# Depthwise convolution on TensorE by even and odd tokens, with 256-column products

**Profile.** The page is one execution under the profiler, slowest core; times in us unless marked ns, Lnnn a source line. Parts: engine busy times, 40 slices in busy tenths (PEclk is TensorE's granted clock), DMA queues, the critical chain, the costliest instruction groups (busy, mean ns, idle before and its releaser), DMA issues.

```text
span 1923.6 us, 31445 instructions
## 1 busy us (share of the span) xinstructions
PE 1884.2 (98%) x11902; PEld 1670.3 (87%) x11902; DVE 1463.7 (76%) x2330; ACT 1021.3 (53%) x1640; POOL 194.1 (10%) x251
## 2 busy tenths in 40 slices
PE   7999999999999999999999999999999999999999
PEld 6989899888778989898898989877778779999897
DVE  8958757777779859677994876756988878769585
ACT  7625434477776526344652644454455766436252
POOL 1121000000001101000110110011111001101010
PEclk9999999999999999999999999999999999999999
DMA  7746672322136556542664654276765376647441
GB/s 251 209 125 169 141 167 73 125 67 66 56 121 177 153 150 177 153 129 87 178 180 130 174 160 121 58 167 162 165 154 132 85 216 167 168 140 187 115 124 61
DMA packets 94662, 271.18 MB, mean 141 GB/s; under 512 B 10568, under 2 KB 10824, under 8 KB 94512
## 3 DMA queue, kind: packets, MB, share of 16 engines
q1 hardware_dynamic: 63456, 201.22, 31.7%
q0 software_dynamic: 29232, 64.50, 19.7%
q10 hardware_dynamic: 1824, 3.44, 1.0%
HBM read 223.07 MB, written 2.28 MB: 117 GB/s over the span
## 4 chain that ended last, share of the span: by engine, by line
PE 81%; DVE 10%; ACT 3%; issue 3%; DMA 1%; ACTq 0%; DVEq 0%; POOL 0%; SPq 0%; POOLq 0%
PE ps_unit L797 12%; PE ps_unit L799 12%; PE ps_unit L798 12%; PE ps_y L861 5%; PE ps_y L863 5%; PE ps_y L862 5%; PE ps_s L861 4%; PE ps_s L863 4%; PE ps_s L862 4%; PE ps_t L861 3%; PE ps_t L863 3%; PE ps_t L862 3%; PE ps_s L797 1%; DVE cv L2450 1%; PE ps_s L798 1%
## 5 line engine op out<-in xcount | busy, mean ns | idle before, releaser
L1395 ACT ACTIVATE gw_hi<-gu 128x512 fp32r<-128x512 f32 (+1 forms) x400 | 319.0, 799 | 150.7 <-PE ps_s L863 69.3
L1929 DVE TENSOR_TENSOR gw_lo<-gu,gw_hi 128x512 fp32r<-128x512 f32 (+1 forms) x400 | 355.2, 902 | 51.8 <-ACT gw_hi L1395 38.7
L797 PE MATMUL ps_unit<-a_hi,w_hi 128*128 128x512 f32 x892 | 351.9, 394 | 10.3 <-DVE w_lo L1857 7.6
L798 PE MATMUL ps_unit<-a_lo,w_hi 128*128 128x512 f32 x892 | 348.1, 390 | 0.0
L799 PE MATMUL ps_unit<-a_hi,w_lo 128*128 128x512 f32 x845 | 329.4, 390 | 0.0
L1330 ACT ACTIVATE w_hi<-raw 128x1024 fp32r<-128x1024 f32 (+1 forms) x125 | 125.2, 1003 | 309.6 <-PE ps_unit L799 302.6
L797 PEld LDWEIGHTS ps_unit<-a_hi,w_hi 128*128 128x128 f32 x892 | 167.6, 188 | 51.3 <-DVE w_lo L1857 12.2
L2062 DVE TENSOR_TENSOR t<-ps_unit,half 128x512 f32<-128x512 f32 x96 | 66.3, 691 | 173.8 <-PE ps_unit L799 173.5
L798 PEld LDWEIGHTS ps_unit<-a_lo,w_hi 128*128 128x128 f32 x892 | 167.7, 188 | 32.8
L799 PEld LDWEIGHTS ps_unit<-a_hi,w_lo 128*128 128x128 f32 x845 | 158.7, 188 | 33.6
L861 PE MATMUL ps_y<-xu_hi,gw_hi 128*128 128x256 f32 x640 | 180.5, 282 | 2.3 <-ACT sqb L1399 2.3
(11 more groups left out here) (322 smaller groups left out, 4664.9 us busy)
## 6 DMA issues: line engine op xcount, KB each, us to landing
gu<-gu_stream_dram SPq DMA_DIRECT2D x176, 512.0 KB, 5.2
raw<-w_stream_dram SPq DMA_DIRECT2D x136, 512.0 KB, 3.4
gu<-gu_stream_dram SPq DMA_DIRECT2D x80, 256.0 KB, 3.1
gu<-gu_stream_dram POOLq DMA_DIRECT2D x80, 256.0 KB, 4.2
gu<-gu POOLq DMA_DIRECT2D x80, 256.0 KB, 3.3
w_lo<-raw POOLq DMA_DIRECT2D x28, 512.0 KB, 5.2
raw<-w_stream_dram SPq DMA_DIRECT2D x32, 384.0 KB, 3.2
w_lo_3rd<-raw POOLq DMA_DIRECT2D x15, 512.0 KB, 5.5
```

What stands on the lines that cost most here:

```text
L797: pe.matmul(ps, lhs_hi, rhs_hi, start=first, stop=False)
L798: pe.matmul(ps, lhs_hi, rhs_lo, start=False, stop=False)
L1395: act.activation(gw_hi[:, w, :], src, ACT.Copy).then_inc(gw_hi_done, 1)
L1929: dve.tensor_tensor(gw_lo[:, w, :], src, gw_hi[:, w, :].bitcast(F32), ALU.subtract).then_inc(gw_lo_done, 1)
```

**Old kernel.**

| | before |
|---|---|
| median of three runs | 1928.14 us |
| profiled execution, time and span | 1925.39 us, 1923.6 us |
| TensorE busy | 1884.2 us (98%) |
| VectorE busy | 1463.7 us (76%) |
| ScalarE busy | 1021.3 us (53%) |
| granted TensorE clock, mean | 0.998 |
| odd mixer's convolution units | between about 1350 and 1480 us |

**Computes.**

```python
def causal_depthwise_conv(x, w, b):              # width 31, 512 channels
    y = lax.conv_general_dilated(x, w[:, None, :], window_strides=(1,),
        padding=[(width - 1, 0)], feature_group_count=x.shape[-1], ...)
    return y + b

def odd_mixer(h, w_in, dw_w, dw_b, ln_g, ln_b, q_norm, k_norm, w_out, rel_bias):
    glu, q, k, v, qi, ki, wi = _split(h @ w_in, ODD_SPLITS)
    ca, cg = jnp.split(glu, 2, axis=-1)
    c = ca * jax.nn.sigmoid(cg)
    c = causal_depthwise_conv(c, dw_w, dw_b)
    c = jax.nn.silu(layer_norm(c, ln_g, ln_b))
    ...                                          # per-head norms of q and k
    yd = dsa_attention(q, k, v, qi, ki, wi, rel_bias)   # top 128 keys of each query, by an index score
    return jnp.concatenate([c, yd], axis=-1) @ w_out
```

**Patch.** The taps on TensorE become 15, 23, 15 and 15, in as many units as before. A block now holds 64 channels: its rows are these channels at even and at odd tokens, its columns the same for the output, and each block covers up to three taps. The input is therefore laid out by phase: ScalarE writes the high part and VectorE the low part of each half of the channels as an even and an odd row of 268 columns, and four DMAs for each tile, issued by ScalarE, move one phase of each half to the other 64 partitions. Each product has 256 columns and writes half a bank. All units of a tile add up in one bank, and VectorE adds the bank to `cv` in four instructions of 64 partitions and 256 columns after the last unit. Four more taps fall to VectorE: one more after the last index unit, and three more in `it` 2.

```diff
-TE_TAPS = (16, 24, 16, 16)
+CONV_UNITS = (2, 3, 2, 2)
+TE_TAPS = [KT * n - 1 for n in CONV_UNITS]
...
-IDX_TAPS = (3, 3, 3, 3, 3)
+IDX_TAPS = (3, 3, 3, 3, 4)
...
-PAIR_TAPS = ((1, 1, 0, 0, 0, 0), (2, 2, 2, 4, 4), (4, 4, 4, 4, 3))
+PAIR_TAPS = ((1, 1, 0, 0, 0, 0), (2, 2, 2, 4, 4), (5, 5, 4, 4, 4))
...
+HALF = P // 2
+PHASE = TH + 12
...
+def units_ahead(n):
+    g = next(g for g, last in enumerate(LAST_OF) if last >= n)
+    return LAST_OF[g - 2] + 1
...
+        def phases_of(x):
+            return x.rearrange("p (n o) -> p o n", o=2)
+        def phase_rows(buf, j, g):
+            at = j % 2 * 2 * T + g * PHASE
+            return buf[g * HALF:(g + 1) * HALF, at:at + 2 * PHASE].rearrange("p (o n) -> p o n", n=PHASE)
+        def taken_rows(j, g):
+            return c_pad[j][g * HALF:(g + 1) * HALF, 0:2 * PHASE]
...
-                if not is_first:
-                    pe.wait_ge(unit_read, n - 1)
+                if not is_first and n not in JOINED:
+                    pe.wait_ge(unit_read, units_ahead(n))
...
+            def conv_blocks(j, c, n, ks):
+                s, ps, lo = n % 2, ps_unit[:, bank(n), :], lo_of_unit[0]
+                for k in ks:
+                    w, g = slice(k * P, (k + 1) * P), k % 2
+                    y, x = slice(g * TH, (g + 1) * TH), j % 2 * 2 * T + 2 * g * PHASE + KT // 2 * c + k // 2
+                    pe.matmul(ps[:, y], w_hi[:, s, w], a_hi[:, x:x + TH], start=(c, k) == (0, 0), stop=False, skip_group_check=True)
+                    pe.matmul(ps[:, y], w_hi[:, s, w], a_lo[:, x:x + TH], start=False, stop=False, skip_group_check=True)
+                    mm = pe.matmul(ps[:, y], lo[:, w], a_hi[:, x:x + TH], start=False, stop=c == CONV_UNITS[j] - 1 and k >= KT - 2,
+                                   skip_group_check=True)
+                return mm
...
                 if c == 0:
-                    pe.wait_ge(c_lo_done, j + 1)
-                at = j % 2 * 2 * T + KT * c
-                x, x_lo = lambda k: a_hi[:, at + k:at + k + T], lambda k: a_lo[:, at + k:at + k + T]
-                blocks(n % 2, range(KT // 2), x, x_lo)
+                    pe.wait_ge(c_lo_done, 2 * (j + 1))
+                    pe.wait_ge(c_moved, 64 * (j + 1))
+                conv_blocks(j, c, n, range(KT // 2))
                 if norms_of is not None:
                     head_ssq(norms_of)
-                blocks(n % 2, range(KT // 2, KT), x, x_lo).then_inc(unit_done, 1)
+                conv_blocks(j, c, n, range(KT // 2, KT)).then_inc(unit_done, 1)
...
                         if it:
                             attend(4 + it - 1, u, it == 1)
+                        if u == 2 and it in (1, 2):
+                            conv_moves(it + 1)
...
-                at = j % 2 * 2 * T
-                act.activation(a_hi[:, at:at + T + DW_TAPS - 1], c_pad[j], ACT.Copy).then_inc(c_hi_done, 1)
+                for g in range(2):
+                    act.activation(phase_rows(a_hi, j, g), phases_of(taken_rows(j, g)), ACT.Copy).then_inc(c_hi_done, 1)
+
+            def conv_moves(j):
+                at = j % 2 * 2 * T
+                act.wait_ge(c_hi_done, 2 * (j + 1))
+                act.wait_ge(c_lo_done, 2 * (j + 1))
+                if j:
+                    act.wait_ge(c_moved, 64 * j)
+                for buf in (a_hi, a_lo):
+                    for g in range(2):
+                        to, taken = slice((1 - g) * HALF, (2 - g) * HALF), slice(g * HALF, (g + 1) * HALF)
+                        act.dma_start(buf[to, at + 2 * g * PHASE:at + (2 * g + 1) * PHASE].bitcast(F32),
+                                      buf[taken, at + PHASE:at + 2 * PHASE].bitcast(F32)).then_inc(c_moved, 16)
...
             def conv_low(j):
-                at = j % 2 * 2 * T
-                w = slice(at, at + T + DW_TAPS - 1)
-                dve.wait_ge(c_hi_done, j + 1)
-                dve.tensor_tensor(a_lo[:, w], c_pad[j], a_hi[:, w].bitcast(F32), ALU.subtract).then_inc(c_lo_done, 1)
+                for g in range(2):
+                    dve.wait_ge(c_hi_done, 2 * j + g + 1)
+                    dve.tensor_tensor(phase_rows(a_lo, j, g), phases_of(taken_rows(j, g)), phase_rows(a_hi, j, g).bitcast(F32),
+                                      ALU.subtract).then_inc(c_lo_done, 1)
...
             def conv_add(j, c, n):
+                if c < CONV_UNITS[j] - 1:
+                    return
                 dve.wait_ge(unit_done, n + 1)
                 dve.wait_ge(dw_done, taps[0])
-                dve.tensor_tensor(cv[j], cv[j], ps_unit[:, n % 2, :], ALU.add).then_inc(unit_read, 1)
+                for g in range(2):
+                    rows = slice(g * HALF, (g + 1) * HALF)
+                    for o in range(2):
+                        y = cv[j][rows, :].rearrange("p (n o) -> p o n", o=2)[:, o, :]
+                        add = dve.tensor_tensor(y, y, ps_unit[o * HALF:(o + 1) * HALF, bank(n), g * TH:(g + 1) * TH], ALU.add)
+                add.then_inc(unit_read, CONV_UNITS[j])
                 dve.wait_ge(unit_read, n + 1)
```

More of the change, by code:

```diff
@@ L1 @@
+import itertools
 from contextlib import ExitStack
@@ L70 @@
 OUT_UNITS = KT + 1
-CONV_UNITS = [n // KT for n in TE_TAPS]
 ODD_IN = [3 + n for n in CONV_UNITS[1:]] + [3]
@@ L90, in in_odd, with bank @@
     return type(n) is int and ODD_START <= n < ODD_END
+JOINED = {ODD_START + first + c for first, n in zip([IDX_IN + GLU_IN] + [b + 3 for b in ODD_BASE[:3]], CONV_UNITS) for c in range(1, n)}
+LAST_OF = []
+BANK = []
+for _n in range(NUNITS):
+    if _n in JOINED:
+        LAST_OF[-1] = _n
+    else:
+        LAST_OF.append(_n)
+    BANK.append((len(LAST_OF) - 1) % 2)
+def bank(n):
+    return BANK[n]
+def units_ahead(n):
+    g = next(g for g, last in enumerate(LAST_OF) if last >= n)
+    return LAST_OF[g - 2] + 1
 def odd_before(slot):
@@ L414, in build @@
         spe_done = sem("spe_done")
-        table_mm = sem("table_mm")
+        single_done = sem("single_done")
         table_done = sem("table_done")
@@ L418, in build @@
         bias_landed = sem("bias_landed")
-        wi_turned = sem("wi_turned")
         wi_done = sem("wi_done")
@@ L436, in build @@
         c_lo_done = sem("c_lo_done")
+        c_moved = sem("c_moved")
         mean_mm = sem("mean_mm")
@@ L478, in out_base @@
             return UNIT_BASE[i + 1] - OUT_UNITS
-        ps_norm = ps_unit[:, (out_base(PHASES.index("odd")) + 1) % 2, :] if "odd" in PHASES else None
+        ps_norm = ps_unit[:, bank(out_base(PHASES.index("odd")) + 1), :] if "odd" in PHASES else None
         def late(i, d, of_late, of_unit):
@@ L501, in late_bank @@
                 return (ps_s, ps_t)[d // 2][:, d % 2, :]
-            return ps_unit[:, (whole_unit(i) if d == SPLIT_TILES else out_base(i) + d + 1) % 2, :]
+            return ps_unit[:, bank(whole_unit(i) if d == SPLIT_TILES else out_base(i) + d + 1), :]
         def gate_bank(j, which):
@@ L812, in start_unit, with blocks @@
                     lo_of_unit[0] = None
-                if not is_first:
-                    pe.wait_ge(unit_read, n - 1)
-            def blocks(s, ks, rhs_hi, rhs_lo, nk=KT, wait=None):
+                if not is_first and n not in JOINED:
+                    pe.wait_ge(unit_read, units_ahead(n))
+            def blocks(n, ks, rhs_hi, rhs_lo, nk=KT, wait=None):
+                s = n % 2
                 lo = w_lo[:, s, :] if lo_of_unit[0] is None else lo_of_unit[0]
@@ L821, in blocks @@
                     w = slice(k * P, (k + 1) * P)
-                    mm = product(ps_unit[:, s, :], w_hi[:, s, w], lo[:, w], rhs_hi(k), rhs_lo(k),
+                    mm = product(ps_unit[:, bank(n), :], w_hi[:, s, w], lo[:, w], rhs_hi(k), rhs_lo(k),
                                  k == 0, k == nk - 1)
@@ L836, in first_units @@
                 start_unit(n, is_first=n < 2)
-                blocks(n % 2, range(KT), of_x(1), of_x(0),
+                blocks(n, range(KT), of_x(1), of_x(0),
                        wait=lambda k: pe.wait_ge(x_lo_done, KT * i + k + 1)).then_inc(unit_done, 1)
@@ L845, in first_units, with x_unit @@
                 start_unit(n, is_first=n < 2)
-                blocks(n % 2, range(KT // 2), of_x(1), of_x(0))
+                blocks(n, range(KT // 2), of_x(1), of_x(0))
                 pe.wait_ge(diag_done, i + 1)
                 pe.matmul(ps_misc[:, :], ones[:, :], diag[:, :], start=True, stop=True).then_inc(rbc_done, 1)
-                blocks(n % 2, range(KT // 2, KT), of_x(1), of_x(0)).then_inc(unit_done, 1)
-            def x_unit(n, s):
+                blocks(n, range(KT // 2, KT), of_x(1), of_x(0)).then_inc(unit_done, 1)
+            def x_unit(n):
                 start_unit(n)
-                blocks(s, range(KT), of_x(1), of_x(0)).then_inc(unit_done, 1)
+                blocks(n, range(KT), of_x(1), of_x(0)).then_inc(unit_done, 1)
             def gu_product(ps, piece, hi, lo, first, wait=None):
@@ L974, in down_part @@
                 g, n = u // KT, UNIT_BASE[i] + u
```

(65 more changed lines are left out.)

**Forecast.** VectorE, nearly back to back from 1357 to 1490 us, was taken to set the pace. +4 us of VectorE work, +5 us of new wait and -4 us of waits for ScalarE gave +5 us: 1933 us, range 1924 to 1941 us.

**Effect.** The kernel now needs 1.3% more time.

The kernel became slower: 1953.07 us against 1927.81 us, medians of four runs each, a ratio of 1.0131 with an interval of 1.0119 to 1.0143, or 25.3 us. The profiled execution took 1953.67 us with a span of 1951.9 us. That of the kernel before took 1925.39 us, 2.4 us under its median, so the traces lie 28.3 us apart and the medians 25.3 us.

What follows compares the result with a forecast made beforehand.

Steps and rivals of the forecast that it cites:

- Almost none of TensorE's 23 us reaches the end: Odd mixer, 1357 to 1490 us: shorter products save TensorE about 23 us, but VectorE is nearly back to back, never waiting for TensorE.
- VectorE gets 6 us more work, 4 us of it in the stretch: Odd mixer: four more taps and longer low halves add 3.0 + 2.9 us to VectorE, about 4 us from 1357 to 1490 us.
- The new wait costs 2 to 3.5 us for each of two tiles: Tiles 2 and 3: copies issued after slot 2's exponentials delay VectorE's inverse norms and scores; +5 us in the sum.
- a little: Tiles 2 and 3: how much later VectorE would get the scores, within the 2 to 3.5 us for each tile.
- An earlier TensorE shortens VectorE's waits for ScalarE by 4 us: Odd mixer: of about 8 us of VectorE waits, all on ScalarE, an earlier TensorE removes 4 us.
- The other outcome that was named: VectorE's waits for ScalarE close, the stretch after 1484 us starts earlier, copies land in time: about 1921 us; faster by over 0.2%: 0.21.

**Why the prediction was right in its direction and wrong in its size.**

The prediction was 1933 us, range 1924 to 1941 us, slower with a chance of 0.52. The kernel took 1953.07 us: slower as forecast, but 25.3 us and not 5 us, and outside the range.

**The main cause:** the copies between partitions, issued by ScalarE late in its fixed order, stop TensorE twice for about 10.5 us and ScalarE once for 3.6 us, and the half clock that follows each stop makes it dearer; with these copies and the wait for them left out, and everything else of the change kept, the kernel took 1931.43 us, 21.6 us less.

**"Almost none of TensorE's 23 us reaches the end": right.** The step was that VectorE, back to back from 1357 to 1490 us, sets the pace there though TensorE is busy 98% of the time. The kernel before with 256-column products as its only difference (the other 256 tokens of these sums left out) took 1927.18 us, a ratio of 0.9998 (0.9988 to 1.0007). Its TensorE was busy 15.8 us less in these 133 us, at a clock of 0.95, and waited more for VectorE's softmax. With twelve of VectorE's multiply-adds cut to 8 tokens besides, 6.4 us of its work, the time fell by 4.9 us.

**"VectorE gets 6 us more work, 4 us of it in the stretch": right.** Four taps of 0.752 us, eight low halves of 0.712 us on 64 partitions instead of four of 0.716 us on 128, and additions that came to 0.6 us more. Without the copies the kernel is 3.6 us over the kernel before. It falls back behind the kernel before by 3.5 us between the q units of pairs 6 and 7, where three of the four taps lie. That this is VectorE's work is inferred from the sum and the place; no run took the taps or the low halves out by themselves.

**"The new wait costs 2 to 3.5 us for each of two tiles": the step that failed.** The sequence was right: copies issued after the exponentials of slot 2, and the head sums and inverse norms late behind them. The size was not. Call lag how much later than in the kernel before VectorE reads the same unit. It grew by 8.8 us between the v unit of pair 5 and the q unit of pair 6, and by 9.7 us one pair later; without copies it grows by 0.3 and 1.1 us there, so each wait cost 8.5 and 8.7 us. Two things make up the difference.

The larger one was not foreseen at all: TensorE, idle for 10.7 us, comes back at half clock. The first half of the unit took 2.7 us and not 1.4 us, the head sums 3.41 us and not 1.84 us, the scores came late as well, and VectorE stood still for 5.46 us and then 2.85 us. With 86 otherwise useless products put into each wait the clock stayed at 1.00 there and the time fell by 6.5 us, to 1946.6 us.

The smaller one is the wait itself. With the clock kept up, the lag still grew by 4.5 and 5.7 us, and that is 4.2 and 4.6 us more than without copies, above the 3.5 us expected at most. TensorE resumed 3.4 us after the end of the exponentials, where 2 to 3 us of copying were estimated. VectorE then waited 2.7 us for the norms, as foreseen, and another 1.4 us for the scores, which was taken for "a little". With the copies issued 7.6 us sooner the waits of TensorE fell from 10.7 and 10.3 us to 6.3 and 5.4 us, and the time to 1944.43 us.

**A term that was not in the sum at all: the copies of tile 1.** They need not be ready for another 40 us, but ScalarE issues them in the middle of the index scores, where TensorE needs the banks that ScalarE empties: 3.6 us for four issues, 3.6 us of wait on TensorE, and half clock for 3.4 us behind it. The lag grew by 5.2 us there. With these copies issued after the last input unit instead, it grew by 0.5 us and the kernel took 1946.52 us, 6.6 us less. I counted only what the copies wait for and what waits for them, and not the time of the engine that issues them.

**"An earlier TensorE shortens VectorE's waits for ScalarE by 4 us": wrong.** From 1357 to 1490 us VectorE's waits for ScalarE were 7.8 us in the kernel before and 7.5 us in the kernel before with 256-column products as its only difference, where TensorE was relieved and nothing else changed. Its wait for the high part of q is 3.7 us in both, and in the kernel after too: ScalarE starts on that part when VectorE has read the unit, whenever TensorE finished it.

The other outcome that was named, about 1921 us with copies that land in time, is not reached even with no copies to wait for: 1931.43 us. The parts add up: the lags give 4.6 us for the copies of tile 1 and 8.5 and 8.7 us for those of tiles 2 and 3. With the 3.6 us that stay without any copies that makes 25.4 us, against 25.3 us measured.

**What to carry to other kernels.**

Before shortening an engine's work, ask in the stretch where that work lies who waits for whom: here VectorE never waited for TensorE, and products of half the length, with 15.8 us less of busy TensorE there, were worth nothing though its share was 98%. A small copy that an engine issues in its program order costs three times: its issue on that engine (2.4 to 3.6 us for four), its landing, and the stop of whoever needs it. Put it where the issuing engine idles and no large transfer is in flight. A stop of TensorE is to be priced with the products that follow it at half clock: about 3 us here for each stop of 10.5 us by the medians, about 4 us by the traces.

**What the runs showed of the hardware.**

After a stop of 10.7 us the granted clock stayed at 0.50 for 9.3 us in which TensorE worked without a gap (from 1439.73 to 1449 us; busy 8.00 of 8.00 us from 1440 to 1448 us); products of 256 columns started every 0.21 us there, against 0.12 us at full clock.

The same 67 KB copy from partition to partition landed after 2.1 us with only the other copies of its tile in flight, and after 5.1 us beside a load and an addition of 512 KB each.

An operation on 64 partitions is as long as one on 128: 712 ns for 64 x 536 elements, 716 ns for 128 x 542. A multiply-add over 8 tokens still takes 216 ns, against 752 ns for 512.

In the profiled execution 2.8 us of the lag are there when the odd mixer begins. From 230 to 242 us, in a part that the change does not touch, the granted clock was 0.72 on average, where it was 1.00 in the kernel before. With the waits filled it was 1.00 there too, and the lag at that point 0.7 us; in the five other runs it was 0.86, and the lag 0.8 to 2.2 us. Why it fell there in some executions and not in others was not tried.
